# Weights and adaLN matrix laid out on the host as rows of the on-chip ring; casts as one transfer each, most of them issued at the head

**Profile.** How to read it: one execution, slowest core, us unless ns; L and a number is a source line. 1 busy time by engine, 2 the same in 40 slices (tenths; PEclk the granted TensorE clock), 3 DMA queues, 4 the chain that set the end, 5 groups by cost and what they waited for, 6 DMA issues and landing times.

```text
span 2695.4 us, 48579 instructions; the slowest of 8 cores (2692.0 to 2695.4 us)
## 1 busy us (share of the span) xinstructions
PE 2276.1 (84%) x14394; PEld 1251.1 (46%) x14394; DVE 1663.1 (62%) x2942; ACT 1452.6 (54%) x3175; POOL 1273.9 (47%) x1225
## 2 busy tenths in 40 slices
PE   3545597999969997999979997999969997999697
PEld 1223443545445553545445553545445553545343
DVE  1274457765678467765778467765678467764271
ACT  1252346764567456764567446664567446653371
POOL 2234425672267334672267334672267434672372
PEclk8767798999989998999979998899989999899899
DMA  9999999735413362235413362225513362224242
GB/s 132 163 149 159 154 192 176 145 108 170 157 56 124 116 207 95 95 112 177 150 64 124 118 198 95 95 94 171 175 48 132 106 207 106 79 97 147 94 140 87
DMA packets 133096, 351.29 MB, mean 130 GB/s; under 512 B 17731, under 2 KB 84460, under 8 KB 114412
## 3 DMA queue, kind: packets, MB, share of 16 engines
q1 hardware_dynamic: 56908, 304.13, 34.3%
q0 software_dynamic: 75936, 44.06, 15.5%
HBM read 375.43 MB, written 48.26 MB: 157 GB/s over the span
## 4 chain that ended last, share of the span: by engine, by line
PE 67%; DVE 13%; issue 7%; ACT 4%; POOL 4%; DMA 2%; another core or an unknown queue 2%; DVEq 1%; POOLq 0%; ACTq 0%; SPq 0%
PE ps L919 33%; PE ps L1172 10%; PE ps L1148 3%; DVE rN L1609 2%; DVE nm L1613 2%; PE ps L959 2%; PE ps L1121 2%; PE ps L1135 2%; DMA rH<-ada_w 2%; PE ps L909 1%; PE ps L1067 1%; PE ps L901 1%; PE ps L1071 1%; PE ps L1057 1%
## 5 line engine op out<-in xcount | busy, mean ns | idle before, releaser
L919 PE MATMUL ps<-uT,wr 128*128 128x512 bf16 x4928 | 1136.8, 382 | 39.6 <-DVE rF L1754 12.5
L919 PEld LDWEIGHTS ps<-uT,wr 128*128 128x128 bf16 x4928 | 473.0, 98 | 569.3 <-issue 62.6
L1172 PE MATMUL ps<-rH,wr 128*128 128x512 bf16 x1408 | 322.0, 381 | 21.8 <-POOL rH L1959 21.8
L1967 POOL TENSOR_TENSOR rF<-rF 128x511 f32<-128x511 f32 x176 | 223.4, 1270 | 159.5 <-DVE rF L1757 143.0
L1576 DVE SCALAR_TENSOR_TENSOR rN<-ps,vec,rN 128x509 f32<-128x509 f32 (+2 forms) x288 | 212.6, 747 | 61.2 <-ACT hdn L1295 41.1
L1959 POOL TENSOR_TENSOR rH<-rF 128x512 bf16<-128x512 f32 x176 | 223.3, 1271 | 56.4 <-ACT rF L1428 41.0
L1172 PEld LDWEIGHTS ps<-rH,wr 128*128 128x128 bf16 x1408 | 135.2, 98 | 174.7 <-issue 28.6
L1870 POOL TENSOR_TENSOR rN<-dqk 128x512 bf16<-128x512 bf16 x64 | 65.7, 1038 | 272.4 <-ACT dqk L1299 211.8
L1953 POOL TENSOR_TENSOR xh<-xh,rH 128x1024 f32<-128x1024 f32 x64 | 150.5, 2353 | 61.2 <-DVE rH L1741 50.4
L1946 POOL TENSOR_TENSOR por<-por,half 128x1 f32<-128x1 f32 x64 | 35.2, 553 | 297.5 <-DVE por L1732 297.4
L1749 DVE SCALAR_TENSOR_TENSOR rF<-ps,vec,rF 128x511 f32<-128x511 f32 x176 | 131.0, 744 | 67.3 <-ACT hff L1415 67.0
(11 more groups left out here) (226 smaller groups left out, 4136.2 us busy)
## 6 DMA issues: line engine op xcount, KB each, us to landing
wr<-wsc_up SPq DMA_DIRECT2D x88, 1024.0 KB, 4.9
wr<-wsc_dn SPq DMA_DIRECT2D x64, 704.0 KB, 4.3
wr<-wsc_ma SPq DMA_DIRECT2D x32, 768.0 KB, 4.4
wr<-wsc_md SPq DMA_DIRECT2D x32, 768.0 KB, 4.8
xnb<-x SPq DMA_DIRECT2D x32, 512.0 KB, 7.0
xh<-x SPq DMA_DIRECT2D x32, 512.0 KB, 7.3
wr<-wsc_wo SPq DMA_DIRECT2D x16, 1024.0 KB, 4.9
out<-xh SPq DMA_DIRECT2D x32, 512.0 KB, 4.7
```

The lines of the kernel that those rows point to most:

```text
L919: i = mm(out=p, lhsT=wu[:, kc, c0:c0 + 128], rhs=uT[t % 2][:, kc, :], start=kc == 0, stop=kc == KC - 1)
L1172: i = mm(out=p, lhsT=wd[:, f, (oc % 2) * 128:(oc % 2) * 128 + 128], rhs=hidT[:, fc, :], start=fc == 0, stop=fc == NPAIR - 1)
L1967: tt(out=acc, in0=acc, in1=fft[pr % 2][:, 1:T], op=ALU.add).then_inc(*G_up.up("v"))
```

**Starting point.**

| what | value |
|---|---|
| time, median of 3 runs | 2695.84 us |
| the profiled execution | 2695.4 us span |
| PE, DVE, ACT, POOL busy | 84%, 62%, 54%, 47% |
| PE busy, 0 to 67 us / 202 to 269 us | 20.80 / 38.65 us |
| PE busy, 575 to 881 us | 275.37 us |
| DMA share, 0 to 67 us / 575 to 881 us | 1.08 / 0.39 |

**Reference program.**

```python
mod = silu(c) @ ada_w + ada_b
sh1, sc1, g1, sh2, sc2, g2 = split(mod, 6)
u = rms_norm(h) * (1 + sc1) + sh1
proj = u @ w_in                     # q, k, v | DeltaNet q, k, v, z, beta, a | two gates
merged = sigmoid(gate_a) * (attention @ w_attn_branch) + sigmoid(gate_d) * (deltanet @ w_dn_branch)
h = h + g1 * rms_norm(merged @ w_out)
u = rms_norm(h) * (1 + sc2) + sh2
y = conv_ffn(u, w_up, conv_w, w_down)   # GeGLU with a causal conv of width 3
h = h + g2 * rms_norm(y)
```

**Change tried.** The host hands over the weights as one flat array in which each unit is 128 rows of its full length, already in the order of the ring, and the adaLN matrix as 12 blocks of 128 rows of 4096 elements. A cast or an adaLN load is then one transfer of 128 rows; before, a row of a transfer was 64 to 512 elements, q took 8 transfers, kvg, ma, md and up 2 each. The casts of md, wo and up (17) are issued at the head, after adaLN step 3; the ma casts go before adaLN step 2; the 8 casts of dn are issued together right after the first DeltaNet round begins.

```diff
+UNIT_LEN = {"q": 4096, "kvg": 8 * 264, "dq": 4096, "dk": 4096, "dv": 4096, "z": 4096}
+UNIT_LEN.update({f"{m}{i}": 12 * 256 for m in ("ma", "md") for i in range(4)})
+UNIT_LEN.update({f"wo{i}": 4096 for i in range(2)})
+UNIT_LEN.update({f"up{i}": 4096 for i in range(NPAIR // 2)})
+UNIT_LEN.update({f"dn{i}{j}": 11 * 256 for i in range(4) for j in range(2)})
...
     if k == "cs":
         i = CASTS.index(f[1])
-        return dn0 - 50.0 + 8.0 * i if i < 6 else dn0 + 55.0 + 14.0 * (i - 6) if i < 17 else 45.0 + 11.0 * (i - 17)
+        return -1e6 if i < 17 else dn0 + 0.01
...
-    ada_w = dram("ada_w", [D, 6 * D])
+    ada_w = dram("ada_w", [12, 128, KC * 512])
+    wts = dram("wts", [UNIT_ALL])
...
+    def unit_src(n):
+        return wts[UNIT_AT[n]:UNIT_AT[n] + 128 * UNIT_LEN[n]].rearrange("(p n) -> p n", p=128)
...
                 for n in names_:
-                    for f, src in unit_src[n]:
-                        pool.dma_start(out=f(wsc[n]), in_=src).then_inc(d_cast[cast_of[n]], 16)
+                    pool.dma_start(out=wsc[n], in_=unit_src(n)).then_inc(d_cast[cast_of[n]], 16)
...
                     i4 = (2 * v + part) % 4
-                    pool.dma_start(out=v3(ada_s[i4], KC, 512), in_=wv(ada_w, v * 1024 + part * 512, 512)).then_inc(d_ada[i4], 16)
+                    pool.dma_start(out=ada_s[i4], in_=ada_w[2 * v + part]).then_inc(d_ada[i4], 16)
...
                 ada_load(v)
-                if v == 3:
-                    cast(["ma0", "ma1", "ma2", "ma3"])
...
-            cast(["q", "kvg", "dq", "dk", "dv", "z"])
+            cast(["q", "kvg", "dq", "dk", "dv", "z", "ma0", "ma1", "ma2", "ma3"])
```

More of the change, by code:

```diff
@@ L31 @@
 AHEAD = NSLOT - 1
+UNIT_LEN = {"q": 4096, "kvg": 8 * 264, "dq": 4096, "dk": 4096, "dv": 4096, "z": 4096}
[3 more added lines that the diff above has]
+UNIT_LEN.update({f"dn{i}{j}": 11 * 256 for i in range(4) for j in range(2)})
+UNIT_AT = {}
+for _n, _l in UNIT_LEN.items():
+    UNIT_AT[_n] = sum(128 * UNIT_LEN[m] for m in UNIT_AT)
+UNIT_ALL = 128 * sum(UNIT_LEN.values())
 def _t5_bucket(dist):
@@ L572, in build_program @@
     escr = dram("escr", [8, NX], kind="Internal")
[L575 to L601, removed]
+    def unit_src(n):
+        return wts[UNIT_AT[n]:UNIT_AT[n] + 128 * UNIT_LEN[n]].rearrange("(p n) -> p n", p=128)
+    wsc = {n: dram("wsc_" + n, [128, UNIT_LEN[n]], BF16, kind="Internal") for n in NAMES}
     with contextlib.ExitStack() as st:
@@ L736, in build_program @@
                 cast_of[n] = "up" + str(int(n[2:]) // 2)
-        cast_n = {c: 16 * sum(len(unit_src[n]) for n in NAMES if cast_of[n] == c) for c in set(cast_of.values())}
+        cast_n = {c: 16 * sum(cast_of[n] == c for n in NAMES) for c in set(cast_of.values())}
         d_cast = {c: sem("d_c_" + c) for c in sorted(cast_n)}
@@ L2012, in load @@
                     w.wait_ge(d_cast[cast_of[n]], cast_n[cast_of[n]])
-                    sp.dma_start(out=wring[u % NSLOT][:, 0:unit_len[n]], in_=wsc[n]).then_inc(d_w[u % NSLOT], 16)
+                    sp.dma_start(out=wring[u % NSLOT][:, 0:UNIT_LEN[n]], in_=wsc[n]).then_inc(d_w[u % NSLOT], 16)
                     nxt[0] += 1
@@ L2074, in _layout_inputs, with _layout_weights @@
     }
+def _layout_weights(inputs):
+    f = lambda n: np.asarray(inputs[n][0], np.float32)
+    rows = lambda w: w.reshape(-1, 128, w.shape[1]).transpose(1, 0, 2)
+    w_in, w_up, w_dn, w_o = rows(f("w_in")), rows(f("ffn_w_up")), rows(f("ffn_w_down")), rows(f("w_out"))
+    w_br = {"ma": (GA, rows(f("w_attn_branch"))), "md": (GD, rows(f("w_dn_branch")))}
+    unit = {"q": w_in[:, :, AQ:AQ + 512].reshape(128, 8, 2, 4, 64).transpose(0, 1, 3, 2, 4),
+            "kvg": np.concatenate([w_in[:, :, AK:AK + 256], w_in[:, :, DBETA:DBETA + 8]], axis=2)}
+    for n, c0 in (("dq", DQ), ("dk", DK), ("dv", DV), ("z", DZ)):
+        unit[n] = w_in[:, :, c0:c0 + 512]
+    for i in range(4):
+        for m, (c0, w) in w_br.items():
+            unit[f"{m}{i}"] = np.concatenate([w_in[:, :, c0 + 256 * i:c0 + 256 * (i + 1)], w[:, :, 256 * i:256 * (i + 1)]], axis=1)
+        for j in range(2):
+            unit[f"dn{i}{j}"] = w_dn[:, 11 * j:11 * (j + 1), 256 * i:256 * (i + 1)]
+    for i in range(2):
+        unit[f"wo{i}"] = w_o[:, :, 512 * i:512 * (i + 1)]
+    for i in range(NPAIR // 2):
+        unit[f"up{i}"] = w_up.reshape(128, 8, 2, NPAIR // 2, 256)[:, :, :, i, :]
+    ada = rows(f("ada_w")).reshape(128, KC, 12, 512).transpose(2, 0, 1, 3)
+    return np.concatenate([unit[n].reshape(-1) for n in UNIT_LEN]), np.ascontiguousarray(ada).reshape(12, 128, KC * 512)
 def kernel(**inputs):
@@ L2084 @@
     f = lambda a: np.ascontiguousarray(np.asarray(a, dtype=np.float32))
-    shared = {
-        "ada_w": f(inputs["ada_w"][0]), "w_in": f(inputs["w_in"][0]), "w_a": f(inputs["w_attn_branch"][0]),
-        "w_d": f(inputs["w_dn_branch"][0]), "w_o": f(inputs["w_out"][0]), "w_up": f(inputs["ffn_w_up"][0]),
-        "w_dn": f(inputs["ffn_w_down"][0]), "relb": f(inputs["rel_bias"]), "consts": consts, "selc": selc, "lmask": lmask,
-    }
+    wts, ada = _layout_weights(inputs)
+    shared = {"wts": wts, "ada_w": ada, "relb": f(inputs["rel_bias"]), "consts": consts, "selc": selc, "lmask": lmask}
     in_maps = []
```

**Predicted.** The head was taken as bound by waits behind GpSimd's casting queue, later time by TensorE. Of 25 us gained in the first DeltaNet round, most is given back at the last adaLN products; 14 us off gives 2682 us, range 2645 to 2730.

**Effect.** The edit cost 4.9% of the run time.

The changed kernel takes 2827.85 us (median of 4 runs, 2825.96 to 2828.79). The ratio to the kernel before is 1.049, 95% interval 1.0473 to 1.0507: 4.9% slower.

A forecast was written before the change was run, and what follows sets the result against it.

The forecast's parts named there:

- The casts become 1.33 to 1.45 times as fast: Casting queue in the head: long rows, bounded by reads at 284 to 310 GB/s, write 142 to 155 GB/s instead of 107.
- The adaLN matrix comes 12 to 15 us sooner: Start of the head: the wait for the adaLN matrix, until 46.5 us before, ends some 12 to 15 us sooner.
- the dk cast and the dq load behind it some 35: Head: after waits for the dk cast to 103.9 us and dq load to 116.4, dq comes some 35 us sooner.
- the reload of the bias through the scratch tensor: Head: 1,024 pieces of 1 KB, 18.5 us before, may take 50 us between longer packets; x's second half waits behind.
- the first DeltaNet round gains 25 us: Head: the first DeltaNet round comes 25 us sooner, most of it given back waiting at the last two adaLN products.
- The last adaLN loads land at 310 to 340 us: Loads for the last two adaLN products, started at 317.8 us before: behind 38 MB of casts, they land at 310 to 340.
- Only the first 350 us are touched: Whole kernel: the change acts on the first 350 us; from about 575 us TensorE bounds it, loading unchanged bfloat16 copies.
- The way to the slower side: Head: memory keeps casts at 107 GB/s, last adaLN products wait until about 410 us, about 2775 us; slower by over 2%: 0.10.

**Why the prediction was wrong.**

The change was forecast to bring a little, 2682 us in a range of 2645 to 2730. It took 2827.85.

The main cause of the outcome: a DMA engine takes a packet of the casting queue and a packet of SyncE's queue in turn, and the change made the casting packets long, on average 12.8 to 16.9 KB written and one in 1.6 to 2.5 us. A load of SyncE in the head then costs its number of packets for each engine, and those ahead of it in its queue, times that. The load of c, 8 KB in 1,024 pieces, took 113.0 us instead of 11.5, and the x loads of the second tile up to 165.8 us instead of 21.0. With rows cut in 8 and in 2, c took 13.1 and 35.7 us; with c alone in 128 pieces it took 15.3 us. Long rows alone, with the casts where they were before, made the kernel 2.1% slower, and the early issue took it to 4.9%. With short rows at the old places nothing of the loss was left (2690.93 us in a single run). The early issue has a price of its own with short rows: 4.1%, though c came in 13.1 us, while GpSimd was held at the issue of the casts until about 213 us.

Point by point:

- *The casts become 1.33 to 1.45 times as fast.* Right in direction, too large: 127 GB/s written in the first 420 us against 107, 1.19 times; that is 255 GB/s read, where 284 to 310 was assumed.
- *The adaLN matrix comes 12 to 15 us sooner, the dk cast and the dq load behind it some 35.* The matrix came 10 us sooner (36.4 us instead of 46.6), but no product could use it before c was there. The dk cast did come sooner: it landed at 69.8 us (5.7 + 64.1) instead of 103.9. The ring load of dq was still issued at 146.2 us, since in SyncE's queue it stands behind everything that c held up.
- *Against it stands one slow transfer, the reload of the bias through the scratch tensor, about 50 us, and the first DeltaNet round gains 25 us.* This is the step that failed. That a transfer slows down between longer casting packets was seen, and then applied to one transfer with 64 packets per engine. Another with 64 packets per engine, c, stands before it, and the whole head hangs on it; nor was it applied to the x loads of the second tile. Both were put at nothing without a reason. The scratch reload itself took 6.9 us, as it was issued when the casting queue had just run dry; with c in 128 pieces it met the casts and took 47.5 us, so its price was about right and its place was not. The casting packets were also taken as eight times as long, while the longest grew from 1 KB to 32 KB. In place of 25 us gained, adaLN step 2, near that round, came 52.6 us later, and the second tile's x added 78.1.
- *The last adaLN loads land at 310 to 340 us, behind the casts, and TensorE waits there.* The loads of steps 4 and 5 landed later, at about 368 to 383 us (issued at 270.7 and 277.5 us, 97.8 and 105.5 us to landing). The place in the queue was read rightly; TensorE didn't wait for them, as it reached step 4 only at 448.5 us. With rows cut in 2 it did, for 22.2 us.
- *Only the first 350 us are touched.* Right in kind: from adaLN step 4 on, the two kernels take 2377.6 and 2375.9 us.
- *The way to the slower side: memory sets the rate and the casts stay at 107 GB/s, 2775 us.* The kernel did come out on that side, and further, for another reason: the casts got faster and starved their neighbour.

**What to carry to other kernels.**

Where two queues share the DMA engines, price a transfer by its packets per engine, with those ahead of it in its own queue, times the other queue's packet time, and look first for the load with the most small pieces; here its bytes said nothing. Longer rows of a background stream are a gain for that stream and a cost for every short load beside it, so reshape the short loads or wait with the stream until they are in. Before background transfers are moved ahead of an engine's other work, count their packets: in rows cut in 8 the early casts made the issuing engine stand still between them, and all that came behind them in its order was late; in whole rows or halves they did not.

**What the runs showed of the hardware.**

- The trade of packets between queues was one for one at every mean size of the casting packets: 1,009 to 1,010 with 16.9 KB, 889 to 887 with 12.8 KB, 1,231 to 1,250 with 3.9 KB (4.78 MB / 1231), and 370 to 377 with 1 KB.
- Where source and destination in HBM were both contiguous, a casting packet was longer than a row: in the stretch with a mean of 16.9 KB (17.07 MB / 1009), 416 of the 1,009 packets in the trace hold 32,768 bytes, four rows of 8 KB, and take 4.5 us each. With rows in 2 pieces, where neighbours in the source are not neighbours in the copy, none was longer than a piece of 4 KB.
- Longer rows sped the casts less than thought. By the pages' queue rows (44.06 MB over share times span) it was 109 GB/s with rows in 8 pieces, 125 in 2, and 127 whole; nearly all of the gain is there at half rows, where c waited 35.7 us and not 113.0.
- GpSimd was held at the issue of casts for up to 24.7 us at a time with rows in 8 pieces and the early issue, and not at all with whole rows or with rows in 2, for the same bytes. In the kernel before, with 64 to 512 elements to a row, it was held for up to 12.3 us at a time. What holds it stays open.

The Trainium skill, in "DMA: Bandwidth & Descriptors", section "Rules for kernel authors", advises to coalesce many small transfers into one large one. No run here speaks against that: with one transfer for a unit and the short rows kept at the old places, the casts ran at 108 GB/s against 105 before, and the kernel took 2690.93 us in a single run. What cost time was the length of the rows and the early issue, not the coalescing.
